# Extra identity products on TensorE ahead of waits of a diffusion backbone kernel

**Trace summary.** How to read it: one execution, slowest core, us unless ns; L and a number is a source line. 1 busy time by engine, 2 the same in 40 slices (tenths; PEclk the granted TensorE clock), 3 DMA queues, 4 the chain that set the end, 5 groups by cost and what they waited for, 6 DMA issues and landing times.

```text
span 2831.6 us, 26708 instructions
## 1 busy us (share of the span) xinstructions
PE 2237.1 (79%) x7056; PEld 1176.9 (42%) x7056; DVE 1700.5 (60%) x4313; ACT 958.1 (34%) x2762; POOL 941.5 (33%) x772
## 2 busy tenths in 40 slices
PE   5767588799688979888877779968866888778886
PEld 3526354355233535344332235546654443323222
DVE  1644567966777466767854454444445677675555
ACT  1111223543455343333433243322202334443333
POOL 0000223433343333444443334410003344446663
PEclk8767799999899989999899999979988999999999
DMA  6344889999889989999999999942339899999997
GB/s 249 139 164 179 341 314 347 368 404 397 314 349 372 388 350 392 365 427 423 414 418 427 427 427 418 425 185 78 118 144 371 326 407 425 416 394 424 427 427 325
DMA packets 138902, 969.94 MB, mean 343 GB/s; under 512 B 17288, under 2 KB 17800, under 8 KB 23440
## 3 DMA queue, kind: packets, MB, share of 16 engines
q0 software_dynamic: 110592, 805.36, 69.6%
q1 hardware_dynamic: 28192, 163.19, 15.3%
HBM read 967.34 MB, written 1.15 MB: 342 GB/s over the span
## 4 chain that ended last, share of the span: by engine, by line
PE 26%; DMA 17%; DVE 13%; issue 5%; POOL 4%; ACT 3%; POOLq 0%; DVEq 0%; ACTq 0%; SPq 0%
DMA ring<-in_uv,rows_idx 16%; PE expert_sum L910 14%; PE bank L754 10%; POOL ring L730 4%; DVE ring L1547 3%; ACT diag L1106 1%; DVE arena L1518 1%; DVE arena L1521 1%; DVE arena L1523 1%; DVE stats L1215 1%; ACT wexp L1103 1%; PE bank L762 1%; ACT L1008 0%; DMA w<-in_ml_w_out 0%; DMA rows<-mod_d 0%
## 5 line engine op out<-in xcount | busy, mean ns | idle before, releaser
L910 PE MATMUL expert_sum<-ring,diag 128*128 128x512 f32 x3072 | 1494.5, 634 | 417.5 <-ACT diag L1106 398.6
L730 POOL DMA_INDIRECT ring<-in_uv,rows_idx x768 | 941.3, 1226 | 1859.4 <-PE expert_sum L910 909.5
L1547 DVE CUSTOM_DVE_ANT_0 ring<-ring,h 128x1024 f32<-128x1024 f32 x768 | 923.0, 1224 | 520.5 <-DMA ring<-in_uv,rows_idx 510.3
L910 PEld LDWEIGHTS expert_sum<-ring,diag 128*128 128x128 f32 x3072 | 586.4, 200 | 1281.4 <-ACT diag L1106 651.9
L1101 ACT ACTIVATE gel<-dots 128x1 f32<-128x1 f32 x768 | 153.9, 200 | 1072.3 <-DVE dots L1547 1071.2
L1106 ACT ACTIVATE diag<-con,wexp 128x128 f32<-128x128 f32 x768 | 308.4, 402 | 25.2
L754 PE MATMUL bank<-ht,w 128*128 128x256 f32 x1088 | 243.7, 383 | 2.4 <-DVEq L1666 1.4
L1103 ACT ACTIVATE wexp<-gel,gates 128x1 f32<-128x1 f32 x768 | 226.1, 294 | 38.1
L754 PE MATMUL bank<-w,ht 128*128 128x256 f32 x960 | 221.6, 393 | 10.2 <-DMA w<-in_ml_w_out 4.7
L754 PEld LDWEIGHTS bank<-ht,w 128*128 128x128 f32 x1088 | 209.0, 192 | 43.3 <-issue 15.6
L754 PEld LDWEIGHTS bank<-w,ht 128*128 128x128 f32 x960 | 189.4, 198 | 44.5 <-issue 17.6
(11 more groups left out here) (158 smaller groups left out, 1314.6 us busy)
## 6 DMA issues: line engine op xcount, KB each, us to landing
w<-in_w_mod SPq DMA_DIRECT2D x48, 1024.0 KB, 8.8
w<-in_w_q SPq DMA_DIRECT2D x28, 1024.0 KB, 6.8
w<-in_ml_w_in SPq DMA_DIRECT2D x18, 1024.0 KB, 4.9
w<-in_ab_w_in SPq DMA_DIRECT2D x14, 1024.0 KB, 6.7
w<-in_ab_w_out SPq DMA_DIRECT2D x12, 1024.0 KB, 8.0
ring<-in_uv,rows_idx POOLq DMA_INDIRECT x768, 11.2
w<-in_ml_w_out SPq DMA_DIRECT2D x8, 1024.0 KB, 5.6
rows<-mod_d SPq DMA_DIRECT2D x14, 512.0 KB, 7.5
```

The source lines that it names most:

```text
L730: pool.indirect_dma_start(out=ring[:, j % RING, :], out_offset=None, in_=a[f"uv{l}"][:, :], in_offset=bass.IndirectOffsetOnAxis(ap=rows_id ...
L910: mm = pe.matmul(expert_sum[:, c * 512:(c + 1) * 512], diag[:, j % NDIAG, :], ring[:, j, D + c * 512:D + (c + 1) * 512], start=(first and ...
L1547: dve.tensor_tensor_reduce(out=r, in0=r, in1=h[:, t, :], scale=1.0, scalar=0.0, op0=ALU.mult, op1=ALU.add, accum_out=dots[:, b:b + 1]).the ...
```

**Old kernel.**

- time, median of 3: 2832.72 us (2830.65 to 2833.89)
- the profiled execution: time, span: 2833.37 us, 2831.6 us
- mean granted TensorE clock: 0.913 of full
- PE / DVE / ACT / POOL busy over the span: 79% / 60% / 34% / 33%
- PE busy and clock in 100 to 150 us: 29.76 of 50 us, 0.60
- the same in 150 to 200 us: 32.99 of 50 us, 0.68
- the same in 250 to 300 us: 24.27 of 50 us, 0.74
- the same in 1850 to 1900 us: 27.20 of 50 us, 0.72
- the same in 2100 to 2150 us: 16.21 of 50 us, 0.69

**Computes.**

```python
for i in range(DEPTH):                       # DEPTH = 2
    hl = modulate(x, sh1l, sc1l); hc = modulate(ctx, sh1c, sc1c)
    if i % 2 == 0:
        yc, yl = mixer_conv_gqa(hc, hl, ...)  # merge(conv_group(a_val, a_gate), attention)
    else:
        yc, yl = mixer_mlstm(hc, hl, ...)     # gates, 4 heads, both directions, merge
    x = layer_norm(ALPHA * x + g1l * yl, ln1_g[i], ln1_b[i])
    x = layer_norm(ALPHA * x + g2l * peer(modulate(x, sh2l, sc2l), ...), ln2_g[i], ln2_b[i])
    ...                                       # the same for ctx while a later layer needs it

def gqa_attend(q, k, v):
    s = jnp.einsum('bqkgd,bskd->bkgqs', q, k).astype(jnp.float32)
    p = jax.nn.softmax(s, axis=-1).astype(v.dtype)
    return jnp.einsum('bkgqs,bskd->bqkgd', p, v)

def peer(h, w_q, sub_k1, sub_k2, u_tab, v_tab):
    ...                                       # top-k of two score products gives eid and g
    act = jax.nn.gelu(jnp.einsum('thed,td->the', u_tab[eid], xb), approximate=False)
    return jnp.einsum('the,thed->td', g * act, v_tab[eid])
```

**Modification.** A table names 22 stages of the two parts without gathers, and with each a number of products. Before TensorE waits for the operands of such a stage it opens the bank of the stage's next job and writes that many products of the identity with the first 384 columns of the constants there, each a float32 product of 128 x 128 by 128 x 384. The job's own first product then starts the bank anew. In the four head stages the batch is written twice, once before each of the two waits.

```diff
     "sc": "PD2A", "av": "DP2A", "conv": "D", "chanc": "PA1", "chans": "DA1", "chan": "DP2A1", "tm": "PD3", "tr": "PA2D2", "r": "PA2D2", "rx": "D", "picka": "DA1", "pickb": "D",
     "begin": "D", "mk": "PA3", "mv": "PD3", "mq": "PA", "mo": "PD", "mg": "PD2", "logf": "DA", "gatesum": "PD", "turnsum": "PA",
     "sel": "P", "score": "P", "decay": "DA", "head": "PDA", "og": "DA", "heads": "DPA"}
+SPARE = {("xn", 0, 0): 9, ("rope", 0, 0): 3, ("rope", 0, 1): 3, ("av0", 0, 0): 3, ("av1", 0, 0): 4, ("av2", 0, 0): 4, ("av3", 0, 0): 4,
+         ("chanc", 0, 0): 5, ("chan", 0, 0): 4, ("tm2", 0, 0): 2, ("yn", 0, 0): 4, ("tr1", 0, 0): 4,
+         ("xn", 1, 2): 16, ("xn", 1, 3): 5, ("head0", 1, 1): 3, ("head1", 1, 1): 1, ("head2", 1, 1): 1, ("head3", 1, 1): 4,
+         ("heads", 1, 1): 8, ("tm0", 1, 3): 5, ("yn", 1, 2): 4, ("tr1", 1, 2): 4}
 
 
 def needs(st):
...
                 if n >= NB:
                     job_drained(pe, n - NB)
 
+            def spare(st, n):
+                if st in SPARE:
+                    open_bank(n)
+                    for _ in range(SPARE[st]):
+                        pe.matmul(bank(n)[:, 0:384], ident, con[:, 0:384], start=True, stop=True)
             def group(n, out, pairs):
 
                 open_bank(n)
...
                     pe.wait_ge(loads["con"], 32)
                 name, l, t = st
                 h_tiles[0] += 1
+                spare(st, J[st])
                 pe.wait_ge(h_ready, h_tiles[0])
                 for j in range(2):
                     n = J[st] + j
...
             def tile_tokens(st):
                 if st[0] == "tm0":
                     jobs_drained(pe, J[st] - 1)
+                spare(st, J[st])
                 by_token(J[st], next_unit(), st[2] % 2)
 
             def tokens(st):
...
 
             def rope(st):
                 t, n = st[2], J[st]
+                spare(st, n)
                 pe.wait_ge(qk_ready, t + 1)
                 turn(n, [(bank(n)[:, c * P:(c + 1) * P], qk[:, t % 2, c * P:(c + 1) * P]) for c in range(4)])
                 if t % 2:
...
                 s, i = st[2], part(st)
                 g, nkc = i % 2, att_jobs(s)
                 turned, n = J[st], J[st] + nkc
+                spare(st, turned)
                 pe.wait_ge(probs_ready, 16 * s + 4 * (i + 1))
                 for kc in range(nkc):
                     m = turned + kc
...
 
             def convolved(st):
                 s = st[2]
+                spare(st, J[st])
                 pe.wait_ge(conv_done, s + 1)
                 for i in range(NS):
                     n = J[st] + i
                     turn(n, [(bank(n)[:, c * P:(c + 1) * P], us[s][:, c, i * P:(i + 1) * P]) for c in range(CC)])
 
             def chan(st):
+                spare(st, J[st])
                 pe.wait_ge(un_ready, st[2] + 1)
                 for b in range(2):
                     n = J[st] + b
...
                         mm = pe.matmul(bank(n)[:, c * P:(c + 1) * P], wu[:, k, c * P:(c + 1) * P], ht[:, k, i * P:(i + 1) * P], start=(k == 0), stop=(k == KD - 1))
                 mm.then_inc(bank_full[n % NB], 1)
                 n += 1
+                spare(st, n)
                 open_bank(n)
                 job_drained(pe, n - 1)
                 for c in range(2):
...
             def head(st):
                 hd, b0 = part(st), J[st]
                 for i in range(2):
+                    spare(st, b0 + i)
                     pe.wait_ge(am_ready, 2 * hd + i + 1)
                     turn(b0 + i, [(bank(b0 + i)[:, kc * P:(kc + 1) * P], am[:, i, kc * P:(kc + 1) * P]) for kc in range(4)])
                 for i in range(2):
...
 
             def heads(st):
                 for i in range(NS):
+                    if i == 0:
+                        spare(st, J[st])
                     pe.wait_ge(y_ready, i + 1)
                     for j in range(2):
                         n = J[st] + 2 * i + j
```

**Estimate beforehand.** In the parts without gathers a chain from TensorE to VectorE or ScalarE and back sets the end, TensorE often at its lower clock. Gains of 34 us less 13 give 21: forecast 2812 us, range 2800 to 2827.

**Effect.** The edit saved 0.76% of the run time.

The changed kernel takes 2810.72 us (median of 4 runs, 2806.59 to 2812.44) against 2833.29 us for the kernel before beside it: 22.57 us less, a ratio of 0.9924 with a 95% interval of 0.9912 to 0.9936. The profiled execution has a span of 2810.4 us and a mean granted clock of 0.932, against 2831.6 us and 0.913 (clocks are given as the profile gives them, as a share of full speed).

What follows compares the result with a forecast made beforehand.

Steps and rivals of the forecast that it cites:

- weight loads: Merges and modulations wait for weights and will swallow some of the gain; within the 13 us taken off, no size of its own.
- the last head's late start: The last head's eight extra products stand where TensorE had no wait, making it about 2 us late.
- batches that begin at the lower clock: Some batches of extra products begin at the lower clock level and overrun; within the 13 us, no size of its own.
- rest of the first part: Rope, the turns of the convolution and channels, merge and router products of the first part: 10 us gained.
- second part: Gate products, projections and sums behind them, turns, last head, merge and router of the second part: 14 us gained together.
- The forecast for a head: Each attention head: turns, values and scores 0.9 us shorter each; four heads gain 10.5 us.
- VectorE's and ScalarE's own pace: Attention scores: only 0.9 of 1.9 us is gained, since VectorE and ScalarE then set the pace.
- The projections' term: Second part: the projections and sums behind the gate products gain 4 us.
- The gate products: Second part: gate products go from 6.98 to 3.7 us.
- The last head, merge and router: End of the second part without gathers: these gain 5 us.
- The way in which it would have been slower: Clock doesn't rise in short waits: four extra products take 5.2 us where 2.55 were free; slower, chance 0.07.
- The price of 2848 us: Kernel's end, near 2848 us, if the clock stays down and such overruns occur in attention and the heads.

Runs made afterwards that it cites:

- the narrow products: All 109 extra products kept in place against the changed kernel, with a stationary operand two columns wide instead of 128; 2806.7 us, ratio 0.9906 to the kernel before.

**Why the prediction was right in the sum and wrong in two of its terms.**

**The main cause.** The kernel became 22.6 us shorter (2833.3 to 2810.7 us) because the extra products raise TensorE's granted clock where useful products follow close behind them, above all in attention, so that these take about half as long. Attention shows it: clock 0.50 before and 0.98 after in 120 to 170 us, four score products in 1.99 us instead of 3.78, and one head every 7.80 us instead of 10.98. Proof that it is the clock and not the presence of work: with one product in each of those waits the clock stayed at 0.50, the heads at 10.98 us and the kernel at 2831.75 us (before: 2831.73); with three or four in rope and attention alone the kernel took 2818.34 us (before, beside it: 2830.71). Products of the same length with a stationary operand of two columns, in the same places, gave 2806.7 us and the same heads of 7.80 us, so for this gain the products didn't have to fill the array.

The clock was 0.50 through all of attention while TensorE worked 32.92 of 50 us with a wait in each head, and 0.98 with the waits filled. Time spent busy is not by itself what raised it, for with one product per wait TensorE was busy for 38.94 of these 50 us and the clock stayed at 0.50.

**The size, 21 us, was close (22.6 measured), but its make-up wasn't right, and that the sum came so near is partly luck.** The prediction summed 34 us of gains and took 13 us off as a lump, for weight loads, for the last head's late start and for batches that begin at the lower clock, without a price for each. The runs with parts of the change split the measured gain so:

| part | forecast, gross, us | measured, us less, by runs with parts of the change |
|---|---|---|
| rope and attention | 10.5 for attention, rope in the 10 below | 12.4 |
| rest of the first part | 10 | 1.4 (9.6 with all but rope and attention, less 8.1), within the noise |
| second part | 14 | 8.1 |

**Attention: mechanism right, one term too small.** The forecast for a head was -0.9 us for turns, values and scores each (over four heads 10.8 us, which the prediction put at 10.5). Turn starts to value starts fell from 2.75 to 1.98 us and value starts to score starts from 1.91 to 1.02, close to the forecast; scores to the next turns fell from 6.33 to 4.81, by 1.5 us and not 0.9. VectorE's four maxima had been spaced by the scores (0.85 us apart before) and now follow every 0.53 us; the share that I gave to VectorE's and ScalarE's own pace was too large. A head became 3.2 us shorter and not 2.7. Rope itself gave little: from its first turns to the first scores it took 6.45 us before and 5.96 after.

**The rest of the first part: the step that failed.** The prediction put 10 us on rope, the turns of the convolution and channels, the merge and the router, as if each of these were on the path and each batch of products would find or make the higher clock. Two things were otherwise. First, two batches ended well before their turns, and the clock was down again when these came: the nine ahead of the first turns at 46.15 us, the turns came at 51.02, at a clock of 0.50 (1.00 in 46 to 49 us, 0.50 in 50 to 55), and still took 1.97 us; the five ahead of the convolution's turns at 200.83 us, the turns came at 205.04 and again took 1.97 (0.87 in 200 to 204 us, 0.50 in 204 to 208; with the products of rope and attention left out, the five ended 2.7 us before the turns, which took 1.97 too). The four behind those turns began at that lower clock (0.52 in 205 to 210 us) and took 4.23 us where the wait had been 3.48. Second, the merge waited for weights in every run: 3.27 us after the change, 2.88 before, 2.83 to 3.42 in four runs without extra products there, 1.39 with the narrow products and 1.83 with all but rope and attention. What did gain is the router: from the turns ahead of it to the first product of the gathers the four runs without extra products there took 46.1 to 46.6 us, the three with them 43.7 to 44.3. This part also looks 8 us better in the two profiles than it is, for the profiled execution before was long there by chance: from the first modulation product behind attention to the gathers it took 139.9 us, and the four other runs without extra products there 131.2 to 132.2.

**The second part: the projections' term failed.** The gate products were forecast to go from 6.98 to 3.7 us and took 4.31. The projections and sums behind them were forecast 4 us shorter; instead they took 24.9 us (1880.13 to 1905.01) against 22.5 (1898.46 to 1920.93), 2.4 longer. The clock, 0.89 in the gate products, was at 0.50 in their first five microseconds, as in the kernel before (0.50 in 1897 to 1902 us), and then 0.93, 0.76 and 0.56, where the kernel before had 0.95 and 1.00 in the next two. With the second part's products alone that stretch took 22.2 us, and three runs that have no extra product in the second part took 22.8, 24.6 and 24.8, so the 2.4 us aren't a price of the change; where the clock changes differs from execution to execution: in two of those three, the clock in four windows of 5 us was 0.77, 1.00, 0.75 and 0.91 (1885 to 1905 us, rope and attention alone, 22.8 us) and 0.74, 0.94, 0.50 and 0.87 (1895 to 1915 us, one product per wait, 24.6 us). The term of 4 us is what failed: the four runs with the products ahead of this stretch took 22.2, 24.9, 24.9 and 25.0 us for it, none clearly less than the 22.5 us before. The last head, merge and router were forecast 5 us shorter. From the first key product (1920.93 and 1905.01 us) to the first product of the second gathers (2141.77 and 2119.39) it is 220.8 us before and 214.4 after, 6.5 less: the last head's weighted sum went from 6.61 to 3.62 us and the turns, merge and router are the rest.

**The extra products of the last head came close to the forecast loss.** The prediction had them late by about 2 us where TensorE had no wait. In the trace, its value products start 33.7 us after the output gate's projections (1995.24 to 2028.90) against 32.3 before (2011.05 to 2043.34), 1.4 us late. The earlier heads' products brought nothing: from 1920.93 to 2011.05 before and 1905.01 to 1995.24 after are 90.1 and 90.2 us.

**The way in which it would have been slower** was a clock that doesn't rise in short waits. It is real, but with too few products and not with these: one per wait left the clock down. The price of 2848 us was never met; of its 15 us, four overruns of 2.65 us in attention are 10.6, and the prediction doesn't itemise the rest. A clock that stayed down with one product cost nothing, since 1.65 us fitted into a wait of 2.55.

What stays open: why the first part outside attention differs by some us between executions, and what fixes the moment at which the clock changes. No run isolates either.

**What to carry to other kernels.**

In a chain that hands work from TensorE to another engine and back, compare the time of a known product with its time in a dense stretch. Here four score products took 3.78 us at a granted clock of 0.50 and 1.99 us at 1.00, and giving TensorE harmless products in its waits made the useful work that much shorter. Such products paid only where the clock did come up (with one per wait it stayed at 0.50) and where the next useful products began while it was still up (ahead of the convolution's turns it was back at 0.50 when they came), so put them close ahead of these, and enough of them (in attention the waits were filled at the upper clock): here one per wait brought 0, two 7 and three to four 12 us. Judge stages by runs with parts of the change rather than by two profiles, since one execution was 8 us long in a stretch that nothing had touched.

**What the runs showed of the hardware that was not expected.**

- TensorE's busy time doesn't tell its clock: 38.94 of 50 us busy at 0.50, 38.67 at 0.76, 38.20 at 0.98, for three kernels that differ only in the extra products. At 0.50 the useful products themselves took about twice as long (four score products 3.78 us, at 1.00 1.99) and counted as busy.
- Products with 2 of 128 stationary columns were followed by the upper clock as much as full ones: 0.93 in 120 to 170 us and heads of 7.80 us.
- Products of 384 columns took 10.48 us for sixteen (0.655 each) at a clock of 1.00 (1853.71 us of the changed kernel), and at 0.50 one took 1.65 us to the end of its last record (142.94 us, one per wait), and two 2.93 us (159.02 us, two per wait): by these two, an estimate of 1.3 us for each further one.
